# Reciprocals of ten norms in two halves, with a unit of weights between them

## The edit

Ten reciprocals of 512 columns on VectorE become two of 256 columns each, with a `yield` between them: a unit's worth of the other generators' work, a weight split among it, stands between the halves. In the head norms the first half is issued one unit earlier than the whole was, and the second where the whole stood. In the output norms the first half stands where the whole stood, and the second half and the products that use it come one unit later than the reciprocal did; for the first two (half 0) the products stay in the round in which they were, and for the last two (half 1) they move one round later, and the `yield` behind them goes.

```diff
+        tail_half = [sem(f"delta_out{c}_half_inverse") for c in range(2)]
...
                 for s in range(1, 7):
-                    yield from rounds(4)
+                    yield from rounds(3)
                     dst, gain = (pair(qT, s - 1), vec("g_q")) if s < 5 else (pair(kT, s - 5), vec("g_k"))
                     e.wait_ge(head_root, s + 1)
-                    e.reciprocal(root_1, root_1).then_inc(head_inv, 1)
-                    e.wait_ge(head_inv, s + 1)
+                    e.reciprocal(root_1[:, 0:S], root_1[:, 0:S]).then_inc(head_inv, 1)
+                    yield
+                    e.reciprocal(root_1[:, S:2 * S], root_1[:, S:2 * S]).then_inc(head_inv, 1)
+                    e.wait_ge(head_inv, 2 * s + 1)
                     e.scalar_tensor_tensor(out=dst, in0=dst, scalar=gain, in1=root_1, op0=ALU.mult,
                                            op1=ALU.mult).then_inc(head_scaled, 1)
...
                 e.wait_ge(tail_act[c], 3 * half + 2)
-                e.reciprocal(wide, wide).then_inc(tail_dve[c], 1)
-                if half == 0:
-                    yield
+                e.reciprocal(wide[:, 0:S], wide[:, 0:S]).then_inc(tail_half[c], 1)
+                yield
+                e.reciprocal(wide[:, S:2 * S], wide[:, S:2 * S]).then_inc(tail_dve[c], 1)
+                e.wait_ge(tail_half[c], half + 1)
                 e.wait_ge(tail_dve[c], b + 1)
...
                 yield
-                if half:
-                    yield
                 at = (8 + h0) * S
```

## The computation

```python
# first layer
q = rmsnorm(q.reshape(b, l, ATT_HEADS, ATT_HEAD_DIM), g_q)       # 8 heads of 128
k = rmsnorm(k.reshape(b, l, ATT_KV_HEADS, ATT_HEAD_DIM), g_k)    # 4 heads of 128
ki = rmsnorm(ki, g_kidx)
y_att = dsa_attention(q, k, v, qi, ki, wi)
# second layer, gated delta net with 8 heads of 128
o = gated_delta_rule(q.reshape(shape), k.reshape(shape), v.reshape(shape), g, beta)
o = o * lax.rsqrt(jnp.mean(o * o, axis=-1, keepdims=True) + NORM_EPS) * norm_w.astype(jnp.float32)
o = o * jax.nn.silu(z.astype(jnp.float32)).reshape(shape)
```

## The kernel as it stood

| | before |
|---|---|
| median of 3 runs | 2675.89 us (2672.46 to 2676.59) |
| profiled execution, its own time | 2677.62 us |
| its span | 2675.8 us |
| TensorE (PE) busy | 2642.0 us, 99% |
| VectorE (DVE) busy | 1741.5 us, 65% |
| ScalarE (ACT) busy | 1322.5 us, 49% |
| weight splits on VectorE (L1262) | 882, 1083.2 us |
| reciprocals of the head norms (L1403) | 6, 20.1 us, from 87.8 to 158.5 us |
| reciprocals of the output norms (L2068) | 4, 13.4 us, from 1604.9 to 1752.8 us |

### Profiler output for the unedited kernel

One profiled execution on the slowest core, in us unless ns is written; L12 is line 12 of the kernel. 1 busy time (PEld: TensorE's weight loads), 2 busy tenths in 40 slices (PEclk: granted clock), 3 DMA queues, 4 the chain that ended last, 5 costly groups with the idle time before them and its releaser, 6 DMA issues. The chain is left out here.

```text
span 2675.8 us, 35946 instructions
## 1 busy us (share of the span) xinstructions
PE 2642.0 (99%) x14484; PEld 2274.5 (85%) x14484; DVE 1741.5 (65%) x2361; ACT 1322.5 (49%) x1903; POOL 208.0 (8%) x182
## 2 busy tenths in 40 slices
PE   9999999999999999999999999999999999999998
PEld 8778888888888888888889888988888888888887
DVE  7888796555556555785776767566665555565555
ACT  6545455535445344565554545455555354454454
POOL 3014001000000000140411300000000000000000
PEclk9999999999999999999999999999999999999999
DMA  7644445555555555566333333355555555555553
GB/s 269 165 166 158 164 167 189 189 191 186 198 181 189 203 186 194 186 251 241 142 133 137 125 127 113 131 198 189 189 197 186 198 188 191 189 189 193 185 200 130
DMA packets 68174, 481.91 MB, mean 180 GB/s; under 512 B 8008, under 2 KB 8136, under 8 KB 11177
## 3 DMA queue, kind: packets, MB, share of 16 engines
q1 hardware_dynamic: 65520, 467.43, 48.8%
q0 software_dynamic: 1968, 10.75, 1.5%
q10 hardware_dynamic: 520, 1.43, 0.1%
HBM read 473.29 MB, written 6.29 MB: 179 GB/s over the span
## 5 line engine op out<-in xcount | busy, mean ns | idle before, releaser
L1262 DVE TENSOR_TENSOR w_lo<-weight_ring,w_hi 128x1024 fp32r<-128x1024 f32 x882 | 1083.2, 1238 | 697.8 <-ACT w_hi L2115 696.7
L2115 ACT CAST w_hi<-weight_ring 128x1024 fp32r<-128x1024 f32 x884 | 916.4, 1048 | 646.0 <-PE bank L545 408.9
L533 PE MATMUL bank<-h,w_hi 128*128 128x512 f32 x2848 | 906.9, 400 | 0.0
L536 PEld LDWEIGHTS bank<-h,w_lo 128*128 128x128 f32 x2848 | 535.9, 188 | 126.6
L533 PE MATMUL bank<-mix,w_hi 128*128 128x512 f32 x1776 | 569.8, 402 | 4.1 <-DVE w_lo L1262 1.9
L536 PE MATMUL bank<-h,w_lo 128*128 128x256 f32 x2848 | 560.8, 278 | 0.0
L533 PEld LDWEIGHTS bank<-h,w_hi 128*128 128x128 f32 x2848 | 437.2, 189 | 7.7 <-issue 5.7
L543 PE MATMUL bank<-w_hi,mix 128*128 128x512 f32 x1056 | 411.2, 389 | 0.0
L544 PE MATMUL bank<-w_lo,mix 128*128 128x512 f32 x1056 | 410.9, 389 | 0.0
L545 PE MATMUL bank<-w_hi,mix 128*128 128x512 f32 x1056 | 410.8, 389 | 0.0
L536 PEld LDWEIGHTS bank<-mix,w_lo 128*128 128x128 f32 x1776 | 335.2, 189 | 79.3
(11 more groups left out here) (369 smaller groups left out, 1758.9 us busy)
## 6 DMA issues: line engine op xcount, KB each, us to landing
weight_ring<-in_w_up SPq DMA_DIRECT2D x128, 1024.0 KB, 4.8
weight_ring<-in_w_down SPq DMA_DIRECT2D x128, 1024.0 KB, 4.8
weight_ring<-in_w_merge SPq DMA_DIRECT2D x32, 1024.0 KB, 4.8
weight_ring<-in_w_gdn SPq DMA_DIRECT2D x24, 1024.0 KB, 4.8
weight_ring<-in_w_papb SPq DMA_DIRECT2D x16, 1024.0 KB, 4.8
weight_ring<-in_w_o SPq DMA_DIRECT2D x16, 1024.0 KB, 4.8
weight_ring<-in_w_xbc SPq DMA_DIRECT2D x12, 1024.0 KB, 4.8
weight_ring<-in_w_q SPq DMA_DIRECT2D x8, 1024.0 KB, 4.8
```

The source lines that it names most:

```text
L533: e.matmul(bank[:, :], w_hi[:, unit_at % UNITS, o + j * P:o + (j + 1) * P], x[:, :, at + j * S:at + (j + 1) * S], start=first and j == 0, ...
L536: done = e.matmul(bank[:, 0:S], w_lo[:, unit_at % UNITS, o + j * P:o + (j + 1) * P], x[:, 0, at + j * S:at + (j + 1) * S], start=False, st ...
L1262: e.tensor_tensor(w_lo[:, i, :], ring[:, p % PIECES, half * UNIT:(half + 1) * UNIT], w_hi[:, i, :].bitcast(F32), ALU.subtract).then_inc(un ...
L2115: e.copy(w_hi[:, i, :], ring[:, p % PIECES, half * UNIT:(half + 1) * UNIT]).then_inc(unit_hi, 1)
```

## Forecast, written ahead of the run

TensorE, busy for 99% of the span, sets the end; only its waits and clock can give time back. Terms -3 + 0.3 + 1 = -1.7 us gave 2674 us, range 2670 to 2678.5.

## Measured

The kernel needs nearly the same time, 0.17% more.

The change made the kernel slightly slower: 2680.2 us median (2677.25 to 2682.08) against 2675.28 us (2672.32 to 2678.51), 22 runs each, a ratio of 1.0017 with a 95% interval of 1.001 to 1.0023.

What follows compares the result with a forecast made beforehand.

Steps and rivals of the forecast that it cites:

- must now wait some 0.6 us for ScalarE's root: Head norms: VectorE waits for the root before the early first half; with 0.15 us added work and the clock, +1 us.
- The gain behind the last two output norms: Last two output norms: the weight split comes early enough, so TensorE's wait and its clock loss mostly go, -3 us.
- a clock loss of 1.7 us: Behind the last two output norms: TensorE's granted clock of 0.66 over 5 us costs 1.7 us, expected mostly to go.
- 0.15 us more for each pair: All ten reciprocals: two halves cost 3.50 us where one took 3.35, adding 0.15 us to each.
- the earlier chain's gain and the later one's loss: First two output norms: TensorE waits for line 2012 behind both halves as before; gain and loss equal, +0.3 us.
- the same sum: Whole kernel: -3 us last output norms, +0.3 us first two, +1 us head norms, together -1.7 us.

## Review

### Why the prediction was wrong

The forecast was 2674 us, slightly faster than before; measured were 2680.2 us against 2675.28, 0.17% slower (interval 0.10 to 0.23%).

**The main cause is the early place of the first half in the head norms** (the norms of the first layer's attention heads, done in six pairs of heads). Issued one unit of weights earlier, the first half asks for ScalarE's root before ScalarE has written it, and VectorE, whose list runs in order, stands still until it comes: 6.4 us in six waits, against 0.2 us before. The weight splits behind it come later by that; VectorE was busy for 91% of this stretch in the kernel before (77.9 us of the 86 from 84 to 170 us) and had little to make it up with, and TensorE's matmuls behind the head norms start 5.5 us later. With only the head norms changed the kernel took 2680.58 us; with the whole reciprocal moved one unit early and nothing split, 2680.71 us with the same 6.4 us of waiting; with the halves kept but not early, 2676.24 us with 0.2 us of waiting. So the loss goes with the place and not with the split. The Trainium skill, "PSUM — Partial Sum Buffer", section "Engine vs sequencer instructions", says that the queues of ScalarE and VectorE are "strict FIFO"; the trace agrees: VectorE idled 1.07 us in front of a first half while the next weight split's operand had been ready for 0.89 us of it (cast from 101.08 to 102.13, reciprocal at 103.02).

**The step that failed is the size of that wait.** The prediction saw it ("must now wait some 0.6 us for ScalarE's root") and gave the head norms 1 us in all, the added work and the clock included; measured were 6.4 us of waiting on VectorE and 5.5 us at TensorE. The figure of 0.6 us fits the fifth pair alone; the prediction has no term for the other five, and gives no reason for that. All six could have been read ahead from the trace of the kernel before. The new place of a first half is one weight split earlier; its wait lasts from the moment at which VectorE is done with the split ahead of that place until the root is written. At the second pair that split starts at 98.43 us, VectorE goes on at 99.57 us, and the root comes from this line of ScalarE, which ends at 100.69 us:

```profile
99.98 0.71 ACT L2260 ACTIVATE arena<-bank,eps 128x512 f32<-128x512 f32 x1
```

The same reading for all six pairs, beside what the kernel after measured:

| pair | new place reached, before (us) | root written, before (us) | difference (us) | wait measured after (us) |
|---|---|---|---|---|
| 1 | 85.28 | 87.80 | 2.52 | 2.46 |
| 2 | 99.57 | 100.69 | 1.12 | 1.07 |
| 3 | 113.66 | 116.50 | 2.84 | 1.07 |
| 4 | 128.56 | 129.70 | 1.14 | 1.07 |
| 5 | 142.08 | 142.71 | 0.63 | 0.58 |
| 6 | 157.17 | 157.69 | 0.52 | 0.18 |

That makes 8.8 us read ahead, against 6.4 us measured: too much, but far from 0.6 us. (At the third pair of the kernel before, ScalarE itself waited 1.61 us for a DMA of weights ahead of the root; the first pair holds ScalarE's table load, 1.28 us just ahead of the root.) In the kernel before, TensorE waited for a split only behind the fifth and sixth pairs (1.80 and 0.53 us), but the stalls of the earlier pairs reached it too: behind the first pair the same two matmuls already start at 99.55 instead of 97.88 us.

**The gain behind the last two output norms (those of the delta rule's output in the second layer) was put too high.** The forecast was -3 us: most of a 1.9 us wait for a weight split and most of a clock loss of 1.7 us. The wait only fell to 1.21 us: the second half and the two products of the second delta chain now stand in front of the next split (1760.74 to 1764.06 us). The clock loss did not come with the wait each time: in three kernels whose output norms are as before (the head norms' part alone, their halves in place, their whole reciprocals early), the same wait of 1.88 to 1.89 us was followed by a granted clock of 1.00. With the output norms alone changed the kernel took 2675.21 us, ratio 0.9999 (0.999 to 1.0008), so a gain of 3 us lies outside the interval, and the 2.7 us that the forecast leaves for all the output norms (-3 + 0.3) at its very end. TensorE's waits in the output norms are some 0.3 to 0.4 us less in that run and 0.7 us less in the kernel after.

**Right:** 0.15 us more for each pair (3500 ns against 3349); and at the first two output norms the earlier chain's gain and the later one's loss nearly cancel (TensorE's waits there for the delta rule's line 2012 are 4.92 us after, 2.23 + 2.69, against 4.94 before, 1.98 + 1.76 + 1.20). With 5.5 us for the head norms in place of 1, and 0 to 0.7 us in place of 3 us, the same sum comes to 5.1 to 5.8 us slower; measured were 4.9 us.

The interval of the run with the halves in place still allows a cost of up to 0.1% (2.7 us) or a gain of 0.07% for the halving itself; that stays open.

### What to carry to other kernels

Before an instruction is moved earlier in an in-order engine's list, read from the trace when its operand is written, at every occurrence, against the moment at which the engine reaches the new place; the sum of the differences is idle time. In an engine as busy as VectorE was here (91%), most of it arrived at the bottleneck: 5.5 of 6.4 us in the kernel after, 5.7 of 6.7 us with the head norms' part alone, and 4.5 of 6.4 us with the whole reciprocals early, measured at the same matmul behind the head norms. If a long instruction is to be cut, leave its first part in place and let the second come later, where the consumer has time; here that cost nothing that the runs can tell from noise, and gained nothing either. Credit for a spell of lower clock should be taken only where it shows in several executions.

### What the runs showed of the hardware

TensorE's spells at the lower of its two levels (1.2 instead of 2.4 GHz) are not fixed to a wait of the program. In the stretch from 1760 to 1765 us the kernel before had a granted clock of 0.66 behind a wait of 1.89 us; in three other kernels with the same instructions there it stayed at 1.00 behind 1.88 to 1.89 us. The stretch from 152 to 156 us, with 0.57 in the kernel before, had 1.00 with only the output norms changed. There is one profile of each kernel, so how often such a spell comes is not known. The Trainium skill, "TensorE: Matmul & The Clock Gate", section "What's actually happening", calls the number of matmuls at the lower clock at a kernel's start "run-variable" for one and the same kernel; the traces agree for the start, where the mean granted clock from 0 to 20 us was 0.91 in the kernel before and 1.00 with only the head norms changed, which come later.
